# A two-layer recurrent decoder step on eight cores: LayerNorm's apply and the MLP's squares change engines, the first tokens' cast and the weight pieces are issued in another way

**Profiler page.** The page is one execution under the profiler, slowest core; times in us unless marked ns, Lnnn a source line. Parts: engine busy times, 40 slices in busy tenths (PEclk is TensorE's granted clock), DMA queues, the critical chain, the costliest instruction groups (busy, mean ns, idle before and its releaser), DMA issues.

```text
span 3023.2 us, 52585 instructions; the slowest of 8 cores (3009.2 to 3023.2 us)
## 1 busy us (share of the span) xinstructions
PE 2454.3 (81%) x15116; PEld 1297.8 (43%) x15116; DVE 1806.5 (60%) x3210; ACT 1619.7 (54%) x2863; POOL 1260.7 (42%) x1468
## 2 busy tenths in 40 slices
...
GB/s 170 127 142 171 136 71 109 169 186 127 188 178 177 167 152 186 208 181 280 220 191 173 168 153 128 151 136 112 126 184 124 135 123 161 139 223 267 266 197 273
DMA packets 111621, 512.26 MB, mean 169 GB/s; under 512 B 14080, under 2 KB 14608, under 8 KB 100112
## 3 DMA queue, kind: packets, MB, share of 16 engines
q1 hardware_dynamic: 101808, 420.04, 43.3%
q0 software_dynamic: 9536, 88.87, 21.9%
...
HBM read 552.41 MB, written 111.35 MB: 220 GB/s over the span
## 4 chain that ended last, share of the span: by engine, by line
PE 47%; DVE 22%; issue 10%; ACT 7%; DMA 6%; POOL 4%; another core or an unknown queue 4%; DVEq 1%; ACTq 0%; POOLq 0%; SPq 0%
PE bank L1139 47%; DVE xc L1896 5%; DVE h L1888 4%; DMA wm_s<-wbf 3%; DVE xc L1893 2%; ACT L1485 2%; DVE Sx L1896 1%; DVE MT L1888 1%; DVE bp L1899 1%; DVE h L1896 1%; DVE hbm_s L2166 1%; DVEq L689 1%; DMA SbSg<-st_gh 1%; POOL Y L2312 1%
## 5 line engine op out<-in xcount | busy, mean ns | idle before, releaser
L1139 PE MATMUL bank<-hbx_s,wm_s 128*128 128x512 bf16 (+1 forms) x3040 | 648.5, 363 | 127.8 <-DMA hbx_s<-hin 80.9
L1139 PE MATMUL bank<-hbm_s,wf_s 128*128 128x512 bf16 (+1 forms) x2560 | 540.0, 364 | 62.9 <-DVE hbm_s L2166 49.5
L1139 PE MATMUL bank<-hid_s,wf_s 128*128 128x512 bf16 (+1 forms) x2560 | 514.3, 356 | 19.0 <-DMA wf_s<-wbf 11.5
L1139 PEld LDWEIGHTS bank<-hbx_s,wm_s 128*128 128x128 bf16 x3040 | 286.2, 102 | 422.4 <-issue 176.4
L2312 POOL TENSOR_TENSOR hid_s<-rl 128x512 bf16<-128x512 f32 (+1 forms) x320 | 313.8, 984 | 340.0 <-ACT rl L1487 295.1
L1485 ACT ACT_TABLE_LOAD x296 | 379.8, 1283 | 108.9 <-PE bank L1139 58.0
L1139 PEld LDWEIGHTS bank<-hbm_s,wf_s 128*128 128x128 bf16 x2560 | 239.7, 102 | 307.1 <-issue 101.6
L1139 PEld LDWEIGHTS bank<-hid_s,wf_s 128*128 128x128 bf16 x2560 | 238.3, 100 | 261.1 <-issue 38.1
L1487 ACT ACTIVATE rl<-bank 128x512 f32<-128x512 f32 (+1 forms) x320 | 169.4, 533 | 285.4 <-PE bank L1139 264.7
L1896 DVE SCALAR_TENSOR_TENSOR h<-h,bank 128x512 f32<-128x512 f32 (+1 forms) x160 | 96.9, 608 | 358.9 <-PE bank L1139 358.7
L1139 PE MATMUL bank<-yT_s,wm_s 128*128 128x512 bf16 (+1 forms) x1280 | 255.5, 361 | 39.9 <-POOL yT_s L2312 20.6
...
## 6 DMA issues: line engine op xcount, KB each, us to landing
wf_s<-wbf SPq DMA_DIRECT2D x320, 512.0 KB, 5.0
wm_s<-wbf SPq DMA_DIRECT2D x310, 512.0 KB, 5.3
wbf<-wts POOLq DMA_DIRECT2D x126, 512.0 KB, 11.7
...
```

The lines of the kernel that those rows point to most:

```text
L1139: return e.matmul(out, lhsT=lhsT, rhs=rhs, start=start, stop=stop)
```

**Old kernel.**

| | us |
|---|---|
| median of three runs | 3028.02 (3023.68 to 3260.17) |
| the profiled execution | 3024.75 |
| its span, slowest core | 3023.2 (all cores 3009.2 to 3023.2) |
| PE busy | 2454.3 (81%) |
| DVE busy | 1806.5 (60%) |
| ACT busy | 1619.7 (54%) |
| POOL busy | 1260.7 (42%) |
| first matmul | 80.86 |

**Reference program.**

```python
D_MODEL = 1024; BATCH = 8; SEQ = 2048; DEC_BATCH = 128; DEC_SEQ = 8; N_META = 16; D_FF = 4096

def _layer_norm(x, g, b):
    mu = jnp.mean(x, -1, keepdims=True)
    var = jnp.mean(jnp.square(x - mu), -1, keepdims=True)
    return (x - mu) * lax.rsqrt(var + LN_EPS) * g + b

def _sq_relu_mlp(h, w1, w2):
    return jnp.square(jax.nn.relu(h @ w1)) @ w2

for layer in range(2):
    if layer % 2 == 0:   # Mamba-2 SSD heads beside a Griffin RG-LRU
        mixed, new = _even_mixer(h, segs, states, p, j)
    else:                # GLA heads beside HGRN2 heads
        mixed, new = _odd_mixer(h, segs, states, p, j, layer)
    h = _layer_norm(ALPHA * h + mixed, ln1_g[layer], ln1_b[layer])
    h = _layer_norm(ALPHA * h + _sq_relu_mlp(h, w1[layer], w2[layer]), ln2_g[layer], ln2_b[layer])
```

**Patch.** It is made of six parts.

1. **LayerNorm's apply.** `lnB` on DVE gets two parts: "d" subtracts the mean from h, and needs only the mean; "m" is one instruction, (h x g) x rstd. ACT adds the bias. For the norm ahead of the MLP ACT writes the sum as bf16 into `hbm_s`, and h itself stays without the bias, so the MLP's second half adds ALPHA x b (`ab1`, 16 columns computed once) with the bank. POOL's part, `lnmr` and `lnC` go.
2. **Squares.** DVE computes bank x relu straight into `hid_s` for all chunks of passes 4 and up and for the even chunks of passes 0 to 3; ACT squares the rest. `rl` gets three buffers.
3. **Sequence masks.** The fourteen products of 128 x 2048 that spread a sample tile's rows over the sixteen sequences (`bm`, `km`) move from POOL to DVE, their mask from f32 to bf16.
4. **Start.** POOL issues the small `wdt` load, the tokens' cast, two tables and then the casts. SP loads the tokens in f32 after weight pieces. The tables get semaphores of their own.
5. **Pitch.** A row of `wbf` is 2080 elements apart from the next, of which 2048 are used.
6. **Orders.** `ORDER` and `BANKS` are written anew for all engines.

```diff
+RL = 3
+def squares_on_vector(p, f):
+    return p >= 4 or f % 2 == 0
+def p1_done(p, f):
+    return ("dve_p1" if squares_on_vector(p, f) else "act_p1", p, f, "s")
...
 ORDER = {
     "act": """
-lnBm.4 lnBm.5 lnBm.6 lnBm.7 p1.0 p1.1 p1.2 p1.3 p1.4 sl.0 p1.5 cv.2 cv.3 sl.1 p1.6 bt.0 p1.7 cv.4 sl.2 bt.1 sl.3 cb.0 cb.1 s1.1.d0 s1.1.d1 cv.5 z.0
+lnBm.6 lnBm.7 p1.0 sl.1 p1.1.r cv.3 cv.4 sl.2 p1.1.s p1.2 sl.3 cb.0 p1.3.r p1.3.s cv.5 p1.4 sl.4 p1.5.r p1.5.s p1.6 sl.5 p1.7.r p1.7.s s1.1.d0 p1.8
...
-    wbf = nc.dram_tensor("wbf", [ALL_PIECES, 128, 2048], BF16, kind="Internal").ap()
+    wbf = nc.dram_tensor("wbf", [ALL_PIECES, 128, 2080], BF16, kind="Internal").ap()[:, :, 0:2048]
...
 # ACT
-                        act(lnmr[s][:, 0:n], b1[:, 0:n], AF.Square, scale=1.0 / D).then_inc(me, 1)
+                        act(r, b1[:, 0:n], AF.Square, scale=1.0 / D).then_inc(me, 1)
...
-                    act(h, h, AF.Identity, scale=pc(nm + "g", col), bias=pc(nm + "b", col)).then_inc(me, 1)
+                    act(hbm_of(p)[:, i, :], h_of(p)[:, i, :], AF.Identity, bias=pc("ln1b", 8 * (p // 5) + i)).then_inc(me, 1)
+                elif kind == "lnBf":
+                    w.wait_ge(*at("dve_lnBf", p, i, "m"))
+                    h = h_of(p)[:, i, :]
+                    act(h, h, AF.Identity, bias=pc("ln2b", 8 * (p // 5) + i)).then_inc(me, 1)
...
                 elif kind == "p1":
+                    r = rl[(32 * p + i) % RL][:, 0:n]
+                    if part == "r":
...
+                        act(r, ps(kind, p, i)[:, 0:n], AF.Relu).then_inc(me, 1)
+                    else:
...
+                        act(hid_of(p)[:, i % 16, :], r, AF.Square).then_inc(me, 1)
...
 # DVE
-                    w.wait_ge(*at("act_lnA" + s, p, 0, "e"))
-                    tt(h, h, lnrstd[s][:, 0:n], ALU.mult).then_inc(me, 1)
-                elif kind == "lnCm":
...
-                    e.tensor_copy(out=hbm_of(p)[:, i, :], in_=h_of(p)[:, i, :]).then_inc(me, 1)
+                    if part == "d":
+                        w.wait_ge(*at("act_lnA" + s, p, 0, "m"))
+                        w.wait_ge(*at("act_ls" + s, p, i, "q"))
+                        w.wait_ge(*at("pool_ls" + s, p, i, "c"))
+                        tt(h, h, lnmean[s][:, 0:n], ALU.subtract).then_inc(me, 1)
+                    else:
+                        w.wait_ge(*at("act_lnA" + s, p, 0, "e"))
+                        w.wait_ge(*at("dve_lnB" + s, p, i, "d"))
+                        stt(h, h, g, lnrstd[s][:, 0:n], ALU.mult, ALU.mult).then_inc(me, 1)
...
+                elif kind == "p1":
+                    w.wait_ge(*at("act_p1", p, i, "r"))
...
+                    tt(hid_of(p)[:, i % 16, :], ps(kind, p, i)[:, 0:n], rl[(32 * p + i) % RL][:, 0:n], ALU.mult).then_inc(me, 1)
...
-                        tt(h, h, ps(kind, p, i)[:, 0:n], ALU.add).then_inc(me, 1)
+                        stt(h, h, dc("ab1", 8 * (p // 5) + i - 8), ps(kind, p, i)[:, 0:n], ALU.add, ALU.add).then_inc(me, 1)
...
 # POOL
                 if kind == "ld":
-                    e.dma_start(out=cb[:, :], in_=cbits_in).then_inc(sem["small"], 16)
-                    e.dma_start(out=wdt[:, :], in_=wdt_in).then_inc(sem["small"], 16)
-                    e.dma_start(out=wax[:, :], in_=rg_w).then_inc(sem["small"], 16)
+                    e.dma_start(out=wdt[:, :], in_=wdt_in).then_inc(sem["wdt"], 16)
...
-                    tt(h, h, lnmr[s][:, 0:n], ALU.subtract).then_inc(me, 1)
...
-                    tt(hid_of(p)[:, i % 16, :], r, r, ALU.mult).then_inc(me, 1)
```

More of the change, by code:

```diff
@@ L132, in steps @@
         return "k0 k" if last else "k"
-    if key == "pool_c2":
+    if key == "dve_km":
         return "m" if last else ""
+    if key == "dve_p1":
+        return "s" if squares_on_vector(p, i) else ""
+    if key == "act_p1":
+        return "r" if squares_on_vector(p, i) else "r | s"
     if key == "pe_c3":
@@ L577 @@
+wf.23 wf.24 wf.25 wf.26 wf.27 wf.28 wf.29 wf.30 wf.31 so.15 hs.0
 """,
@@ L708 @@
 NCM = 1184
-CB = {"ident": 0, "ones": 128, "mneg": 256, "mnegS": 768, "sel": 896, "selp": 912}
-NCB = 912 + 1024
+CB = {"ident": 0, "ones": 128, "mneg": 256, "mnegS": 768, "sel": 896, "selp": 912, "seqm": 1936}
+NCB = 912 + 1024 + 16
 FIRST = {"a": 0, "b": A_PIECES, "c": A_PIECES + F_PIECES, "d": A_PIECES + F_PIECES + C_PIECES}
@@ L759, in build @@
         sem = {key: ctx.enter_context(nc.semaphore(key)) for key in sorted(total)}
-        for nm in (["hbx", "h0", "h1", "consts", "small", "small1", "cst", "fin"] + ["wm%d" % j for j in range(RM)] + ["wf%d" % j for j in range(RF)]
+        for nm in (["hbx", "h0", "h1", "consts", "wdt", "cb", "wax", "small1", "cst", "fin"] + ["wm%d" % j for j in range(RM)] + ["wf%d" % j for j in range(RF)]
                    + ["wc%d" % j for j in range(NCAST)] + ["hs%d" % j for j in range(5)] + ["ys0", "ys1"]
@@ L803, in build @@
         yT_s = put("yT_s", 8192, BF16)
-        rl = [put("rl%d" % j, 512) for j in range(2)]
-        lnx, lnq, lnmean, lnrstd, lnmr = {}, {}, {}, {}, {}
+        rl = [put("rl%d" % j, 512) for j in range(RL)]
+        grs = put("grs", 512)
+        lnx, lnq, lnmean, lnrstd = {}, {}, {}, {}
         for s in "mf":
@@ L810, in build @@
             lnrstd[s] = put("lnrstd" + s, 512)
-            lnmr[s] = put("lnmr" + s, 512)
         arena = place[0]
@@ L1154, in pe_program @@
                     w.wait_ge(sem["hbx"], 16 * (p + 1))
+                if kind in ("bt", "s1", "s2", "sv", "gn", "lsm", "lsf"):
+                    w.wait_ge(sem["cb"], 16)
                 if kind == "dt":
-                    w.wait_ge(sem["small"], 48)
+                    w.wait_ge(sem["wdt"], 16)
                     wv = wdt[:, :].rearrange("p (k j) -> p k j", k=8)
@@ L1466, in pe_program @@
                     ins.then_inc(me, 1)
-                    freed[b] = at("act_p1", p, i, "r")
+                    freed[b] = at("dve_p1", p, i, "s") if squares_on_vector(p, i) else at("act_p1", p, i, "r")
                 elif kind == "p2":
```

902 lines of the change are left out of this document (448 added, 454 removed), and 36 rows, old and new, of tables (BANKS, FIXED).

**Forecast.** Limits differ by stretch: PE bounds layer 1 at 94% busy, while a third of its 569 us idle lies in the DMA-full first 316 us. Terms 96 + 23 + 22 + 12 + 10 + 16 = 179 off 3024.75 give 2845 us, range 2765 to 2935.

**After the run.** The edit saved 7.4% of the run time.

The changed kernel took 2808.45 us (median of four runs, 2792.99 to 3067.5) beside 3030.78 for the kernel before. The ratio is 0.9256, with a 95% interval of 0.9211 to 0.9301. Both groups have one run in which a die ran at a lower clock; ratios leave such runs out. The profiled execution took 2792.99 us with a span of 2791.1, 232 us less than that of before. The forecast was 2845 us, 2765 to 2935; as a difference between profiled executions, which is how its sum was made, 232 us went where 179 were forecast.

The account below looks back on a forecast made before the run.

Parts of the forecast that it names:

- rival (C): Whole kernel: new order adds waits, and half of (B) comes with rival (A); about 3000 us, chance 0.08.
- signs listed: First output projection near 220 us, MLP matmul near 300; loads under 10; GpSimd 650, VectorE 1900 to 1950; pass 3 12.
- Start, -96 to 220 us: Kernel start to pass 0's first output projection: 316 us falls to 220 with tokens first and smaller cast packets.
- upper bound: Start: GpSimd's queue, waiting for casts, lets the first output projection come at 221, or 229 with the second f32 load.
- rival (A): Split casts do nothing for loads, still 34 us; tokens' wait gives 56, total 109 less: 2915 us, chance 0.18.
- Pitch: Weight copy's rows: smaller cast packets let loads through, near 5 us; padding itself worth nothing; cost nothing to 50 us DMA.
- Second stretch -23: First output projection to first MLP matmul of pass 0: 103 us falls to 80, at most -38.
- LayerNorm: New VectorE steps at 0.9 us, between 0.61 and 1.3; PE back 8 us sooner at pass 3's MLP.
- Squares, masks, totals: VectorE squares 135 us, masks about 39 at 2.8, bank release free; VectorE total 1948, GpSimd about 650.
- The other stretches, -22, -12, -10, -16: Rest of layer 0, change to layer 1, layer 1 (fifth, hardly shorter), last pass: savings from LayerNorm and GpSimd waits.
- (B): VectorE becomes the bound: +496 us of work at contended prices, half of it bare; 3094 us, chance 0.04.
- (D): More gain: faster VectorE in the start -11, layer 0 gives half its idle time, -60; 2765 us, chance 0.12.

Follow-up runs that it names:

- a_back: Changed kernel, order kept, with contiguous weight rows, tokens' cast behind eight casts, squares and LayerNorm's mean subtraction back on GpSimd: 0.9656, 2918.87 us.
- b_all: Kernel before, old order, plus early tokens, pitch, new LayerNorm apply and squares off GpSimd; masks stay there, subtraction waits for inverse deviation: 0.9812, 2980.38 us.
- h_new: Changed kernel with VectorE's square reading the relu tile twice and PE's bank freed by ScalarE's relu: 0.9226, 2790.03 us.
- a_hxlate: Changed kernel with the tokens' cast behind the first eight casts of weight pieces: 0.9279, 2819.82 us.
- b_pitch: Kernel before with only the pitched rows of 2080 elements, so casts of 128 rows of 2048: 0.9933, 3015.78 us.
- a_flat: Changed kernel without the pitch, rows of 2048 again, so casts of 16 rows of 16384: 0.9268, 2819.85 us.

**Why the prediction came out as it did.**

The four corners, as ratios:

| | old order | new order |
|---|---|---|
| old parts | 1 | 0.966 (a_back, with some new parts left) |
| new parts | 0.981 (b_all, with some left out) | 0.926, 0.923 (h_new) |

**The sign and the range held; the account behind them did not.** The sum had a term for each part by stretch, 179 us, and none for the new order, which only rival (C) named, as a loss. The step that failed is that division: idle time of PE in a stretch was credited to the part that its longest wait named. The parts alone (b_all) bring 50 to 57 us. The new order with a_back's parts brings 3.4%, and on top of b_all's parts 5.6 to 5.9%; b_all's parts are worth 1.9% in the old order, and what a_back takes back is worth about 4% in the new. By these numbers each is worth more with the other. How much more is not settled, since the corners are not clean: b_all lacks the masks on VectorE and the early subtraction, which the new order uses, and a_back keeps the masks and the new product. That the total fell in the range is in part luck: a start term that was too large (-96 for -64) and parts that bring a third of their sum were made up by an order and a faster PE that had no term. Of the signs listed, the tokens at 16 us and GpSimd at 648 us came; the times of the first output projection and the first MLP matmul, the loads under 10 us, VectorE's total, pass 3's wait and the fifth stretch did not.

**Start, -96 to 220 us:** missed, -64 to 252. The first output projection is at 316 us before, at 294 with the pitch, at 287 with the earlier tokens too and in b_all, and at 252 in the changed kernel: 29 of the 64 us are the parts and 35 come with the order, and the term gave all to the parts. The upper bound, GpSimd's queue of casts at 221 to 229, had the right beginning. The chain of work that ended last starts with

```profile
3.94 23.09 DMA wbf<-wts
27.54 49.15 DMA wbf<-wts
```

and GpSimd waits 55.7 us in all for casts to land. But from 180 us on the chain runs through ScalarE, VectorE and GpSimd to the RG-LRU's last step, with no landing of a cast in it, and that had no term. The wait for tokens was priced at its length by rival (A), 56 us; a_hxlate puts it at 37 us at the first output projection and, in the whole, below what the runs resolve.

**Pitch:** the mechanism was right, 41.4 to 15.8 us by b_pitch, and 44.3 to 16.2 us by a_flat in the first 60 us. It was worth about 20 us in the old order; in the new it brings the first output projection 21 us forward and nothing measurable in the whole. The Trainium skill (DMA: Bandwidth & Descriptors, section Latency and other measured facts) has it that 192 bytes of padding on a row pitch of 4 MiB restored no rate. The pitch here is 4 KiB and the padding 64 bytes, and no run parts the padding from the split; the trace agrees as far as it goes, since a single cast lands later with the pitch, 48.5 against 40.0 us. The Trainium skill (DMA: Bandwidth & Descriptors, section Queues, rings and completion order) also says that an engine takes turns between its queues packet by packet. The traces agree in kind, with loads faster beside casts of small packets; they came down to 16 us and not to 5.

**Second stretch -23:** -5 measured; PE's idle there went from 38 to 26 us.

**LayerNorm:** the steps cost 0.62 to 0.70, at the low end of 0.61 to 1.3, not 0.9. PE's waits for the MLP's bf16 tile fell from 49.5 us to 28.3 in b_all and to 10.1 in the changed kernel. At pass 3 it did not come out as a 12 us wait but like this:

```profile
1136.18 0.58 ACT L1512 ACTIVATE lnmeanm<-bank 128x512 f32<-128x512 f32 x1
...
1137.00 3.10 DVE L1923 TENSOR_TENSOR h<-h,lnmeanm 128x512 f32<-128x512 f32 x5 [4.06 <-ACT lnmeanm L1512]
...
1142.48 0.69 DVE L1931 SCALAR_TENSOR_TENSOR lnrstdm<-bank,lnrstdm 128x512 f32<-128x512 f32 x1 [2.38 <-PE bank L1161]
...
1143.09 1.88 DVE L1923 TENSOR_TENSOR h<-h,lnmeanm 128x512 f32<-128x512 f32 x3
...
1144.89 5.38 DVE L1931 SCALAR_TENSOR_TENSOR h<-h,pcol_s,lnrstdm 128x512 f32<-128x512 f32 x8
...
1151.08 0.37 PE L1191 MATMUL bank<-cm_s,rg_Btok 64*16 64x64 f32 x2 [8.68 <-DVE dexp L1923]
...
1153.24 7.12 PE L1161 MATMUL bank<-hbm_s,wf_s 128*128 128x512 bf16 x22 [1.26 <-ACT ebl L1512]
```

Five subtractions stand ahead of the variance's step, the eight products take 5.38 us, and the tile is ready at about 1151. PE idles 8.7 us under another name and then waits 1.26. From the mean (1136.2) to the first MLP matmul it is 17.1 us, 20.9 before and 12.2 in the prediction: the products came cheaper than it said, but the variance's step starts only at 1142.5, and so the inverse deviation is there 8.4 us behind the mean and not 4.2 as the prediction had it. With the subtraction on GpSimd (a_back) the product takes 1001 ns, without it 685. The Trainium skill (SBUF — State Buffer, section Who interferes with whom) says that a VectorE instruction with two inputs in SBUF contends with a GpSimd instruction that reads SBUF; the trace agrees, by these two numbers.

**Squares, masks, totals:** squares at 591 ns (0.61 said), masks at 2284 (2.8 said), the release of banks free as said. GpSimd 648 us (650 said). VectorE 1826 us, not 1948: what was added cost what the total had (LayerNorm steps 194 us for 196, squares 148 for 135, `km` 27), and nearly all of the missing 120 us are untouched operations that got cheaper (`xc` 25, `MT` 21 and smaller ones), which had no term.

**The other stretches, -22, -12, -10, -16:** PE's idle time fell by 36, 14, 38 and 30 us. The fifth was called hardly to be shortened since PE is 94% busy there; it lost over half of its 69 us idle and its granted clock rose from 0.96 to 1.00. PE's own time had no term either: 32 us less over the span, at 0.943 and not 0.920. The clock rose with PE's idle time gone; no run sets it apart.

**Rivals:** (B) did not come, VectorE being cheaper and not dearer. (A)'s premise, that the split does nothing for the loads, is refuted by b_pitch and a_flat, and its 56 us for the tokens are too much; that the start gives less than its waits last is what it had right. (D)'s 2765 lies about as far from the 2808 measured as the forecast does: the third and fourth stretches gave 50 of their 159 us idle, a third, between the forecast's quarter and (D)'s half. Its further 60 us do not follow from the rows: half of 159 is 80, of which 34 were in the sum, so 46.

What the order does, seen in all waits of PE, first of b_all and then of the changed kernel:

```profile
PE bank L1138 <- POOL MT L2439: 56.3, 18, 9.8
PE bank L1138 <- DMA wm_s<-wbf: 52.4, 2, 39.1
...
PE bank L1138 <- ACT hbm_s L1486: 28.3, 5, 16.3
PE bank L1207 <- DVE xc L1902: 25.4, 15, 6.9
```

```profile
PE bank L1161 <- DMA wm_s<-wbf: 47.5, 23, 5.9
PE bank L1161 <- POOL yT_s L2370: 27.5, 2, 25.8
...
PE bank L1161 <- POOL MT L2479: 18.2, 12, 4.2
...
PE bank L1161 <- ACT hbm_s L1512: 10.1, 4, 5.5
```

With nearly the same parts PE waits 18 us for `MT` (25 in h_new) and not 56, 10 for `hbm_s` and not 28, and no long wait for `xc` is left (3.9 us in the like row); its waits for mixer weights stay near 50. The likely reading is that the new lists put other matmuls where PE used to stand ahead of an operation of the recurrence or of a LayerNorm. Which words of the lists do it below the level of halves stays open; it was not tried.
